# Indirect gathers that leave out empty slots, in a two-layer hybrid trunk step with sixteen experts

## The chip, the cores and the metric

The kernel runs on one core of a Trainium2 chip (trn2). The metric is the time of one execution on the device, in microseconds (us), lower is better. The core has five engines with queues of their own: TensorE (PE), VectorE (DVE), ScalarE (ACT), GpSimd (POOL) and SyncE (SP), and 16 DMA engines that move data between the device's memory (HBM), and the core's SBUF.

## The reference

Two streams of 128 tokens with 1024 features each (a prompt, and noisy latents) go through two layers with separate conditioning. Layer 0 mixes tokens with attention and a gated MLP, layer 1 with centred pooling. Each layer ends in a mixture of experts, which is what the change touches:

```python
def moe(h, router_w, router_b, w_gate, w_up, w_down):
    t = h.reshape(B * S, D)
    scores = jax.nn.sigmoid(jnp.einsum('td,de->te', t, router_w))
    sel = scores + router_b
    grp_score = lax.top_k(sel.reshape(-1, N_EXPERT_GROUPS, EXPERTS_PER_GROUP), TOP_K)[0].sum(-1)
    g_idx = jnp.argmax(grp_score, axis=-1)
    in_grp = (jnp.arange(N_EXPERTS) // EXPERTS_PER_GROUP)[None, :] == g_idx[:, None]
    _, e_idx = lax.top_k(jnp.where(in_grp, sel, -jnp.inf), TOP_K)
    wts = jnp.take_along_axis(scores, e_idx, axis=-1)
    wts = wts / jnp.sum(wts, axis=-1, keepdims=True)
    gates = jnp.sum(jax.nn.one_hot(e_idx, N_EXPERTS) * wts[..., None], axis=1)
    g = jnp.einsum('td,edf->tef', t, w_gate)
    u = jnp.einsum('td,edf->tef', t, w_up)
    a = jax.nn.silu(g) * u * gates[:, :, None]
    return jnp.einsum('tef,efd->td', a, w_down)
```

There are 16 experts in 4 groups, top 2 of one group, and 256 tokens in a layer (both streams). Each expert has three matrices of 1024 x 512 float32 numbers, 2 MiB each. All numbers are float32.

## The kernel before, in words

**Weights.** A ring of 9 slots of 2 MiB in SBUF takes every large weight, loaded by SP's queue in one written order (`load_pair`, L340 to L353, for the experts). The 16 experts of a layer are taken as 8 pairs (expert p and p + 8); a pair has six units: gate, gate, up, up, down, down. SP issues a unit when the slot that it goes to has been read by TensorE (`wait_expert_unit`, L335), so up to nine units are loaded or under way ahead of their use.

**Slots.** A pair has 128 slots, one for each of the 128 rows that TensorE takes at a time, 64 for each expert (or 96 and 32 where the first has over 64 tokens). `route` on VectorE (L1171 to L1258) chooses the experts, ranks each expert's tokens, and builds one-hot maps from token to slot (`one_hot`, L1260). TensorE multiplies these maps with `pick` (`slot_tables`, L586 to L594): columns 0 to 2 of `pick` hold the token's gate in three bfloat16 parts, column 3 the token's number, from the constant table (C_TOK, L86; copied at L1337). What comes out for a slot is the number of its token and its gate; for a slot without a token it is 0 and 0. The first pair's slots are made first (L1228 to L1235), the seven others later (L1249 to L1256). Three copies take the token numbers out of PSUM: L1235 (`slot_row`, int32, first pair), L1251 (`slot_tok`, float32, first pair), L1255 (`slot_tok`, the others, from which L1256 makes `slot_row`). Where an expert has more tokens than slots, an overflow branch (`overflow`, L418) computes the rest; the constant table's last columns (C_AT, L89 and L90) turn the order of slots, so that the first expert's slot 0 stands in partition 64 and the second's in partition 32.

**Gathers.** The normalized tokens `h` are written to HBM as 256 rows of 4 KB (`hd`, L406). For each pair GpSimd starts an indirect DMA (L414) that fetches, for each of the 128 partitions, the row that `slot_row` names, into `xs[p % 2]`, one of two buffers of 512 KB (one lies in `work`, one in `hT`). It waits for the slot rows, and from the third pair on for the transposes that read the buffer two pairs before. A slot without a token fetches row 0.

**A pair on TensorE** (`pair`, L687 to L735): gate projection and up projection out of the ring (`four_tiles`, L611 to L621, 64 matmuls of 512 columns each), the transposes of the next pair's gathered rows (L600), the scatter of the pair before (L636), the down projection in two halves (64 matmuls together). The scatter multiplies the pair's output rows with a map of slot to token and gate (`scatter_map`, L1305): it compares `slot_tok` with 0 to 255 and multiplies with `slot_gate`, so that a slot whose gate is 0 adds nothing.

The order around the change is written out by hand. On TensorE the first pair's slot table, then weights for other layers' modulation (layer 0) or zeroing (layer 1), then the slot tables of the other seven pairs (L591, through `before`, L737), the accumulators' zeroing in layer 0 (L548), the first transposes (L600), and pair 0. On GpSimd's queue stand, in a layer, the two writes of `h` and the eight gathers.

Of the kernel before, what the change touches and what calls it, by code (L numbers as in the profile page):

```python
# [26 lines left out]
ALU = mybir.AluOpType  # L27
# [3 lines left out]
P = 128  # L31
D = 1024
KD = D // P
NS = 2
# [26 lines left out]
C_TOK = C_PART + NPART - 1  # L61
# [4 lines left out]
def constant_table():  # L66

    t = np.zeros((P, C_N), np.float32)
    i = np.arange(P)
    t[:, C_ID:C_ID + P] = np.eye(P)  # L70
    t[:, C_UP:C_UP + P] = i[:, None] < i[None, :]
    t[:, C_ONE:C_ONE + P] = 1.0
    for g, w in enumerate(WINDOWS):
        lo = np.clip(i - w // 2, 0, P)
        hi = np.clip(i - w // 2 + w, 0, P)
        band = ((i[:, None] >= lo[None, :]) & (i[:, None] < hi[None, :])) / (hi - lo)[None, :].astype(np.float32)
        t[:, C_POOL + g * P:C_POOL + (g + 1) * P] = band - np.eye(P)
    for s in range(NS):
        t[:, C_SEL + s * P:C_SEL + (s + 1) * P] = ((i % 32 < 2 * NPART) & (i % 2 == s))[:, None]
    for part in range(1, NPART):  # L80
        t[:, C_PART + part - 1] = -(i % 32 >= 2 * part).astype(np.float32)
    t[:, C_CMP:C_CMP + NE] = (i % 32)[:, None] == np.arange(NE)[None, :]
    t[:, C_IOTA:C_IOTA + NTILE * CAP] = np.arange(NTILE * CAP)
    t[:, C_RANK:C_RANK + 16] = 16 - np.arange(16)
    t[:, C_RANK + 16:C_RANK + 20] = 4 - np.arange(4)
    t[:, C_TOK:C_TOK + NS] = i[:, None] + P * np.arange(NS)  # L86


    t[:, C_AT:C_AT + P] = (i + CAP) % P  # L89
    t[:, C_AT + P:C_AT + P + CAP] = (np.arange(CAP) + CAP // 2) % CAP  # L90
    inv = np.float32(10000.0) ** (-np.arange(16, dtype=np.float32) / 16)
    for half, pos in enumerate((i // GRID_W, i % GRID_W)):
        ang = pos.astype(np.float32)[:, None] * inv[None, :]
        for part, sign in ((0, -1.0), (1, 1.0)):
            c = half * 32 + part * 16
            t[:, C_COS + c:C_COS + c + 16] = np.cos(ang)
            t[:, C_SIN + c:C_SIN + c + 16] = sign * np.sin(ang)
    return t


NPAIR = NE // 2
# [34 lines left out]
def trunk_kernel(nc, x_prompt, x_sample, cache_k, cache_v, c, c_ctx, norm1_g, norm2_g, w_ada, b_ada,  # L136
# [5 lines left out]
    with ExitStack() as ctx:  # L142
        def sb(name, shape, dt=F32):
            return ctx.enter_context(nc.sbuf_tensor(name, shape, dt))

        def sem(name):
            return ctx.enter_context(nc.semaphore(name))
# [18 lines left out]
        slot_tok = sb("slot_tok", [P, NPAIR])  # L166
        slot_gate = sb("slot_gate", [P, NPAIR])
        slot_row = sb("slot_row", [P, NPAIR], I32)
# [10 lines left out]
        bank = [ctx.enter_context(nc.psum_tensor(f"bank{i}", [P, 512], F32)) for i in range(8)]  # L179
# [89 lines left out]
        slots_psum, rows_ready, h_out = sem("slots_psum"), sem("rows_ready"), sem("h_out")  # L269
        xs_in = [sem("xs_in0"), sem("xs_in1")]  # L270
# [23 lines left out]
        def tile_count(per_tile, l, u, q, start=1):  # L294


            return OVF_TILES * per_tile * u + (OVF_TILES * per_tile * (NE + 1) * l + per_tile * q + start)

        @block.sync
        def _(eng):  # L300
# [12 lines left out]
            def unit(name):  # L313
                i, _, before = UNIT[name]
                kind, u = name
                if before:
                    wait_used(before)
                elif i == 4:
                    eng.wait_ge(att_ready, 2)
                    eng.wait_ge(o_psum, 2)  # L320
                    eng.wait_ge(state_out, 32)
                if kind == "pool":
                    dst = slot(i, 2048).rearrange("p (m n) -> p m n", m=8)
                    eng.dma_start(dst, pool_v).then_inc(w_landed[i], 16)
                    return
                if kind == "ada":
                    rows, cols = 2 * (u % 4), 2048 * (u // 4 % 3)
                    eng.dma_start(slot(i).rearrange("p (k n) -> p k n", k=2),
                                  ada_v[u // 12, :, rows:rows + 2, cols:cols + 2048]).then_inc(w_landed[i], 16)
                    return  # L330
                src = {"win": lambda: win_v[:, :, 512 * u:512 * u + 512],
                       "wout": lambda: wout_v[:, :, 512 * u:512 * u + 512]}[kind]()
                eng.dma_start(slot(i).rearrange("p (k n) -> p k n", k=KD), src).then_inc(w_landed[i], 16)
# [6 lines left out]
            def load_pair(l, p):  # L340

                start, _, last_unit = LAYER[l]
                for j in range(PAIR_UNITS):
                    n = PAIR_UNITS * p + j
                    i = (start + n) % NSLOT
                    if n >= NSLOT:
                        wait_expert_unit(l, n - NSLOT)
                    elif last_unit[i]:
                        wait_used(last_unit[i])
                    elif l:  # L350
                        wait_expert_unit(0, NPAIR * PAIR_UNITS - NSLOT + len(second_units) + n)
                    w, k = ((w_gate, KD), (w_up, KD), (w_down, KF))[j // 2]
                    eng.dma_start(slot(i), expert_weights(w, l, p + NPAIR * (j % 2), k)).then_inc(w_landed[i], 16)  # L353
# [42 lines left out]
        @block.gpsimd  # L396
        def _(eng):
            eng.wait_ge(qk_ready, 3)
            eng.dma_start(state_k[0, 0].rearrange("t h c d -> t (h c d)"), qk[:, 0, 1, :]).then_inc(state_out, 16)
            eng.wait_ge(win_evac, 5)  # L400
            eng.dma_start(state_v[0, 0].rearrange("t h d -> t (h d)"), vv[:, 0, :]).then_inc(state_out, 16)
            eng.wait_ge(state_out, 32)
            for l in range(2):
                for s in range(NS):
                    eng.wait_ge(h_ready, 4 * (2 * l + 1) + 2 * s + 2)
                    eng.dma_start(hd[s * P:(s + 1) * P, :], h[:, s, :]).then_inc(h_out, 16)  # L406
                eng.wait_ge(h_out, 32 * (l + 1))
                for p in range(NPAIR):
                    eng.wait_ge(rows_ready, 2 * l + 1 + (p > 0))
                    if p == 1:  # L410
                        eng.wait_ge(ovf_pe, tile_count(OVF_PE, l + 1, 0, 0))
                    if p >= 2:
                        eng.wait_ge(xgT_psum, NPAIR * l + p - 1)
                    eng.indirect_dma_start(xs[p % 2], None, hd,  # L414
                                           bass.IndirectOffsetOnAxis(ap=slot_row[:, p:p + 1], axis=0)
                                           ).then_inc(xs_in[p % 2], 16)

        def overflow(eng, own, per_tile, l, tile, landed=(), before=lambda: None):  # L418

# [656 lines left out]
        def _(eng):  # L1076
            steps = [0]

            def chain(ins):

                steps[0] += 1
                ins.then_inc(dve_step, 1)
                eng.wait_ge(dve_step, steps[0])
# [87 lines left out]
            def route(l):  # L1171
# [60 lines left out]
                eng.tensor_scalar(of_b[:, :], counts[0:1, 0:NPAIR], CAP + 0.5, None, ALU.is_lt)  # L1232
                chain(eng.tensor_tensor(cf, counts[0:1, :], room[0:1, :], ALU.subtract))
                eng.wait_ge(slots_psum, 2 * l + 1)
                eng.tensor_copy(slot_row[:, 0:1], bank[5][:, 3:4]).then_inc(rows_ready, 1)  # L1235
                chain(eng.tensor_scalar(cf, cf, 0.0, None, ALU.max))
                chain(eng.tensor_reduce(cm, cf, axis=AX_X, op=ALU.max))
                chain(eng.tensor_scalar(cw, cf, cm, None, ALU.is_equal))
# [9 lines left out]
                    split(4)  # L1248
                one_hot(0, 1, NPAIR - 1)  # L1249
                one_hot(1, 1, NPAIR - 1).then_inc(S_ready, 1)  # L1250
                eng.tensor_copy(slot_tok[:, 0:1], bank[5][:, 3:4])  # L1251
                eng.tensor_reduce(slot_gate[:, 0:1], bank[5][:, 0:3], axis=AX_X, op=ALU.add)
                eng.wait_ge(slots_psum, 2 * l + 2)
                rest_v = bank[4][:, 4:4 * NPAIR].rearrange("p (n c) -> p n c", c=4)
                chain(eng.tensor_copy(slot_tok[:, 1:NPAIR], rest_v[:, :, 3]))  # L1255
                eng.tensor_copy(slot_row[:, 1:NPAIR], slot_tok[:, 1:NPAIR]).then_inc(rows_ready, 1)  # L1256
                eng.tensor_reduce(slot_gate[:, 1:NPAIR], rest_v[:, :, 0:3], axis=AX_X, op=ALU.add).then_inc(routed, 1)
                eng.wait_ge(routed, l + 1)  # L1258
# [1 line left out]
            def one_hot(half, q, n):  # L1260

                e = NPAIR * half + q
                wide = P - CAP * half
                shape = [P, NS, n, wide]
                slot_of = rt[:, 192:224].rearrange("p (s e) -> p s e", s=NS)
                return eng.tensor_tensor(S[half][:, :, q:q + n, :],  # L1266
                                         slot_of[:, :, e:e + n].unsqueeze(3).broadcast_to(shape),
                                         col(C_AT + P * half, wide).unsqueeze(1).unsqueeze(1).broadcast_to(shape),
                                         ALU.is_equal)
# [82 lines left out]
            for i in range(4):  # L1352
                t, s = i // 2, i % 2
# [30 lines left out]
            for g, (s, b0, heads) in enumerate(((0, 0, 4), (1, 2, 2), (1, 4, 2))):  # L1384
                eng.wait_ge(score_psum, g + 1)
                h0 = 2 if g == 2 else 0
                for cm in range(2):
                    chain(eng.tensor_reduce(mx[:, s, cm, h0:h0 + heads],
                                            bank[b0 + cm][:, :].rearrange("p (h t) -> p h t", h=heads),
                                            axis=AX_X, op=ALU.max))  # L1390
# [72 lines left out]
```

## Time and profile before

| what | us |
|---|---|
| median of 3 runs | 790.14 |
| lowest and highest of them | 786.01 and 790.98 |
| the profiled execution, in all | 785.47 |
| its span, from the first to the last instruction | 783.6 |
| PE busy in it | 651.8 (83%) |
| DVE, ACT, POOL busy in it | 189.7, 101.1, 18.9 |

All rows further down are of the one profiled execution, with times from its span's start. In the profile's page the span is cut into 40 equal slices of 19.6 us, one digit each, in tenths. A stretch's row gives busy us of each engine with the number of instructions in parentheses, the granted TensorE clock as a share of full speed, the busy share of the 16 DMA engines and the GB/s that they moved. In rows of the timeline the first two numbers are start and duration in us, and the bracket says how long the engine stood idle ahead of it and what ended that. `L414` is line 414 of the kernel. HBM was read at 281.55 MB in all.

### The profile page before, as it was taken

The page shows a single profiled execution, that of the slowest core. Times are in us where ns is not written, and L with a number is a line of the kernel's source. Part 1 is how long each engine was busy: PE and PEld are TensorE (multiplying, and loading weights), DVE is VectorE, ACT ScalarE, POOL GpSimd, SP SyncE. Part 2 cuts the span into 40 slices and gives each one's busy share as a digit, 9 for nine tenths or more (in the row PEclk, how much of TensorE's full clock was granted, in tenths as well). Part 3 has the DMA queues.
Part 4 walks back from the last instruction along what each step waited for, and adds up shares of the span by engine and source line. Part 5 has one row for each costly group of instructions (what it writes and reads, how often), then busy time and mean ns, then how long its engine had stood idle before and what let it go on. Part 6 is the DMA issues. An engine that isn't in the chain of part 4 may idle for free.

```text
span 783.6 us, 10551 instructions
## 1 busy us (share of the span) xinstructions
PE 651.8 (83%) x4444; PEld 245.0 (31%) x4447; DVE 189.7 (24%) x509; ACT 101.1 (13%) x202; POOL 18.9 (2%) x26
## 2 busy tenths in 40 slices
PE   3499999798749999889898988343999999888985
PEld 0054445333223333223233224122333332332321
DVE  0457106327630101000010027664000100100103
ACT  0110106212020000000000012211001000000001
POOL 0000000000000000000000000001000000000000
PEclk9689999999859999999999999655999999999998
DMA  8989435979999999999999999962699999999961
GB/s 341 372 317 392 187 125 195 423 305 417 432 401 426 426 426 427 427 427 425 430 427 427 424 416 421 424 283 68 244 422 427 425 424 428 427 427 427 428 258 54
DMA packets 35802, 286.00 MB, mean 365 GB/s; under 512 B 4100, under 2 KB 5892, under 8 KB 17316
## 3 DMA queue, kind: packets, MB, share of 16 engines
q1 hardware_dynamic: 32132, 272.12, 83.5%
q0 software_dynamic: 3040, 11.01, 3.7%
q10 hardware_dynamic: 576, 2.10, 0.7%
q8 instruction: 40, 0.66, 0.3%
q14 instruction: 14, 0.11, 0.0%
HBM read 281.55 MB, written 3.67 MB: 364 GB/s over the span
## 4 chain that ended last, share of the span: by engine, by line
PE 58%; DMA 25%; DVE 12%; issue 3%; ACT 1%; SPq 0%; DVEq 0%; ACTq 0%
PE bank L619 31%; DMA ring<-in_w_up_dram 16%; PE bank L769 9%; PE bank L636 5%; DMA ring<-in_w_gate_dram 4%; DMA ring<-in_w_ada_dram 4%; PE bank L843 3%; PE bank L491 2%; PE bank L600 2%; DVE h L1134 1%; DVE x L1152 1%; DVE work L1146 1%; PE bank L535 1%; DVE h L1120 1%; DVE hT L1266 1%
## 5 line engine op out<-in xcount | busy, mean ns | idle before, releaser
L619 PE MATMUL bank<-ring,work 128*32 128x512 f32 (+1 forms) x3072 | 352.4, 616 | 32.4 <-DMA ring<-in_w_up_dram 20.5
L619 PEld LDWEIGHTS bank<-ring,work 128*32 128x32 f32 x3072 | 100.5, 113 | 279.8 <-issue 279.8
L1317 DVE TENSOR_TENSOR work<-work,bank 128x512 f32<-128x512 f32 x16 | 11.0, 688 | 258.6 <-PE bank L619 258.6
L769 PE MATMUL bank<-ring,hT 128*128 128x512 f32 x160 | 71.0, 606 | 0.8 <-ACT hT L937 0.8
L491 PE MATMUL bank<-ring,condT 128*32 128x512 f32 x384 | 53.2, 696 | 21.3 <-DMA ring<-in_w_ada_dram 20.7
L636 PE MATMUL bank<-hT,work 128*128 128x512 f32 x128 | 60.2, 596 | 1.8 <-DVE hT L1321 1.8
L907 ACT ACTIVATE work<-bank 128x512 f32<-128x512 f32 x53 | 31.0, 597 | 234.4 <-PE bank L600 136.9
L1321 DVE COPY hT<-bank 128x512 f32<-128x512 f32 x16 | 11.1, 692 | 159.7 <-PE bank L619 159.7
L769 PEld LDWEIGHTS bank<-ring,hT 128*128 128x128 f32 x160 | 31.0, 195 | 39.7 <-issue 39.7
L971 ACT ACTIVATE work<-bank 128x512 f32<-128x512 f32 x16 | 9.6, 597 | 162.2 <-PE bank L619 162.2
L636 PEld LDWEIGHTS bank<-hT,work 128*128 128x128 f32 x128 | 22.2, 192 | 21.5 <-issue 21.5
L843 PE MATMUL bank<-ring,hT 128*128 128x512 f32 x64 | 28.7, 599 | 0.0
L491 PEld LDWEIGHTS bank<-ring,condT 128*32 128x32 f32 x384 | 12.2, 120 | 51.0 <-issue 35.9
L506 PE MATMUL bank<-modp,sel_b 32*128 32x512 bf16 x48 | 10.4, 457 | 20.4 <-DVE work L1146 8.7
L591 PE MATMUL bank<-pick,hT 128*128 128x4 bf16 (+1 forms) x64 | 5.8, 191 | 19.2 <-issue 15.5
L535 PE MATMUL bank<-tab,h 128*128 128x128 f32 x64 | 12.4, 353 | 9.6 <-DVE h L1137 9.6
L1146 DVE TENSOR_TENSOR work<-bank,work 128x512 f32<-128x512 f32 x16 | 11.1, 691 | 37.1 <-ACT work L907 36.7
L907 ACT ACTIVATE hT<-bank 128x512 f32<-128x512 f32 x16 | 9.6, 597 | 74.3 <-PE bank L619 74.3
L843 PEld LDWEIGHTS bank<-ring,hT 128*128 128x128 f32 x64 | 11.8, 190 | 14.5 <-issue 14.5
L937 ACT ACTIVATE hT<-bank 128x512 f32<-128x512 f32 x16 | 9.2, 595 | 44.6 <-PE bank L535 44.3
L535 PEld LDWEIGHTS bank<-tab,h 128*128 128x128 f32 x64 | 10.3, 206 | 14.6 <-DVE h L1137 11.9
L1017 ACT ACTIVATE ring<-bank 128x512 f32<-128x512 f32 x10 | 6.0, 598 | 55.7 <-PE bank L769 55.7
(184 smaller groups left out, 358.9 us busy)
## 6 DMA issues: line engine op xcount, KB each, us to landing
ring<-in_w_gate_dram SPq DMA_DIRECT2D x32, 2048.0 KB, 29.6
ring<-in_w_up_dram SPq DMA_DIRECT2D x32, 2048.0 KB, 31.1
ring<-in_w_down_dram SPq DMA_DIRECT2D x32, 2048.0 KB, 30.3
ring<-in_w_ada_dram SPq DMA_DIRECT2D x24, 2048.0 KB, 17.2
ring<-in_w_in_dram SPq DMA_DIRECT2D x5, 2048.0 KB, 20.7
ring<-in_w_out_dram SPq DMA_DIRECT2D x2, 2048.0 KB, 9.6
h_rows<-h POOLq DMA_DIRECT2D x4, 512.0 KB, 9.8
gam<-in_norm_g_dram ACTq DMA_DIRECT2D x3, 512.0 KB, 10.2
```

The source lines that it names most:

```text
L491: mm(bank[ADA_BANK[b]][32 * g:32 * g + 32, :], condT[:, k, :], w[:, g, :], start=k == 0, stop=False, skip_group_check=True)
L506: return mm(out, sel_b[32 * g:32 * g + 32, s * P:(s + 1) * P], modp[32 * g:32 * g + 32, (3 * l + u // 4) % 4, :], start=True, stop=True)
L535: last = nc.tensor.transpose(bank[4 + j][:, kk * P:(kk + 1) * P], h[:, s, 4 * j + kk::KD], ident)
L600: last = nc.tensor.transpose(bank[6 + k // 4][:, (k % 4) * P:(k % 4 + 1) * P], src[:, k::KD], ident)
L619: last = mm(out[c0:c1, :], lhs[:, k, c0:c1], w[:, width * k + first:width * k + first + 512], start=k == 0, stop=k == nk - 1, skip_group_c ...
L636: last = mm(bank[2 * s + q][:, :], STg[n % 2][:, s, :], ysb[:, q, :], start=False, stop=False, skip_group_check=True)
L769: last = mm(bank[i % 2][:, :], hT[:, k, s * P:(s + 1) * P], w[:, k, :], start=k == 0, stop=k == KD - 1)
L843: last = mm(bank[ri][:, :], hT[:, k, s * P:(s + 1) * P], w[:, k, :], start=k == 0, stop=k == KD - 1)
L907: return eng.activation(dst, b[:, cols], ACT.Copy)
L1146: ins = eng.tensor_tensor(tmp, bank[ri % 4][:, :], gate[:, ri % 2, :], ALU.mult)
L1317: eng.tensor_tensor(act, act, bank[5][:, :], ALU.mult).then_inc(act_ready, 1)
L1321: eng.tensor_copy(ysb[:, 1, :], bank[7][:, :]).then_inc(y_dve, 1)
```

## The change

The token's number in the constant table is lowered by 256, so that tokens have -256 to -1; where the number is taken out of PSUM, 256 is added. A slot with a token has 0 to 255 as before, and one without has 256. The indirect DMA gets a bound of 255 and is told that an index beyond it is no error: such a row isn't fetched, and the slot's partition of `xs` keeps what it held. In the scatter's map a number of 256 equals none of 0 to 255.

```diff
-    t[:, C_TOK:C_TOK + NS] = i[:, None] + P * np.arange(NS)
+    t[:, C_TOK:C_TOK + NS] = i[:, None] + P * np.arange(NS) - NS * P
...
                     eng.indirect_dma_start(xs[p % 2], None, hd,
-                                           bass.IndirectOffsetOnAxis(ap=slot_row[:, p:p + 1], axis=0)
-                                           ).then_inc(xs_in[p % 2], 16)
+                                           bass.IndirectOffsetOnAxis(ap=slot_row[:, p:p + 1], axis=0),
+                                           bounds_check=NS * P - 1, oob_is_err=False).then_inc(xs_in[p % 2], 16)
...
                 eng.wait_ge(slots_psum, 2 * l + 1)
-                eng.tensor_copy(slot_row[:, 0:1], bank[5][:, 3:4]).then_inc(rows_ready, 1)
+
+                eng.tensor_scalar(slot_row[:, 0:1], bank[5][:, 3:4], float(NS * P), None, ALU.add).then_inc(rows_ready, 1)
...
-                eng.tensor_copy(slot_tok[:, 0:1], bank[5][:, 3:4])
+                eng.tensor_scalar(slot_tok[:, 0:1], bank[5][:, 3:4], float(NS * P), None, ALU.add)
...
-                chain(eng.tensor_copy(slot_tok[:, 1:NPAIR], rest_v[:, :, 3]))
+                chain(eng.tensor_scalar(slot_tok[:, 1:NPAIR], rest_v[:, :, 3], float(NS * P), None, ALU.add))
```

## Rows read from the trace of the kernel before

**Rows 1.** The page's slices: DMA share in tenths, GB/s.
```profile
DMA  8989435979999999999999999962699999999961
GB/s 341 372 317 392 187 125 195 423 305 417 432 401 426 426 426 427 427 427 425 430 427 427 424 416 421 424 283 68 244 422 427 425 424 428 427 427 427 428 258 54
```

**Rows 2.** Busy time by stretch, with clock, DMA share and GB/s last.
```profile
303.00:445.00 142.00, 126.88 (x996) 41.50 (x1000) 10.58 (x18) 10.75 (x18) 1.87 (x2) 0.95 1.01 427
...
655.00:750.00 95.00, 84.03 (x660) 27.92 (x654) 7.18 (x12) 7.76 (x13) 0.94 (x1) 0.96 1.01 427
```

**Rows 3.** PE's waits for weights in both expert loops (total us, times, longest).
```profile
PE bank L619 <- DMA ring<-in_w_up_dram: 20.5, 9, 2.9
...
PE bank L619 <- DMA ring<-in_w_gate_dram: 5.5, 4, 2.1
```

**Rows 4.** The chain (first two rows), and PE's timeline behind two waits.
```profile
251.43 20.81 PE bank L619 x192
...
277.23 20.74 PE bank L619 x192
...
443.09 7.07 PE L619 MATMUL bank<-ring,work 128*32 x64 [1.74 <-DMA ring<-in_w_up_dram]
...
749.37 8.66 PE L619 MATMUL bank<-ring,work 128*32 x64 [2.71 <-DMA ring<-in_w_up_dram]
```

**Rows 5.** The page's DMA queues: packets, MB, share of 16 engines.
```profile
q0 software_dynamic: 3040, 11.01, 3.7%
```

**Rows 6.** POOL's timeline: gathers, first and last of each stretch that counts, and two more.
```profile
214.08 0.99 POOL L414 DMA_INDIRECT work<-h_rows,slot_row  x1 [18.98 <-DVE slot_row L1235]
226.34 0.97 POOL L414 DMA_INDIRECT hT<-h_rows,slot_row  x1 [11.27 <-DVE slot_row L1256]
...
363.83 0.94 POOL L414 DMA_INDIRECT hT<-h_rows,slot_row  x1 [30.75 <-PE bank L600]
...
533.88 0.98 POOL L414 DMA_INDIRECT work<-h_rows,slot_row  x1 [17.20 <-DVE slot_row L1235]
...
564.75 0.94 POOL L414 DMA_INDIRECT hT<-h_rows,slot_row  x1 [18.38 <-PE bank L600]
...
667.40 0.94 POOL L414 DMA_INDIRECT hT<-h_rows,slot_row  x1 [26.72 <-PE bank L600]
```

**Rows 7.** Stretches of 1 us at the end of the last weights.
```profile
753.00:754.00 1.00, 1.00 (x13) 0.25 (x9) 0.00 (x0) 0.00 (x0) 0.00 (x0) 1.00 0.99 410
...
757.00:758.00 1.00, 1.00 (x13) 0.16 (x5) 0.00 (x0) 0.00 (x0) 0.00 (x0) 1.00 0.31 131
758.00:759.00 1.00, 1.00 (x7) 0.52 (x4) 0.69 (x1) 0.00 (x0) 0.00 (x0) 1.00 0.00 0
```

**Rows 8.** Groups of VectorE instructions by line: busy us, mean ns.
```profile
L1305 DVE TENSOR_SCALAR work<-tab,slot_tok,slot_gate 128x256 f32<-128x256 f32 x16 | 6.5, 405 | 2.9 <-issue 2.9
L1255 DVE COPY slot_tok<-bank 128x7 f32<-128x7 f32 x2 | 0.3, 165 | 9.6 <-PE bank L591 9.6
L1232 DVE TENSOR_SCALAR of_b<-bank 1x8 int32<-1x8 f32 x2 | 0.3, 154 | 0.1
```

**Rows 9.** Gathers' landings (layer 0's first, layer 1's first, all); what uses them.
```profile
DMA to landing us min/median/max: 5.6/5.6/5.6
...
DMA to landing us min/median/max: 4.4/4.4/4.4
...
DMA to landing us min/median/max: 4.4/10.7/14.2
...
227.28 0.85 PE L600 MATMUL bank<-tab,work 128*128 128x128 f32 x3
...
248.79 1.10 PE bank L600 x8
...
542.78 1.92 PE bank L600 x8
```

## The prediction

> **What bounds the kernel now.** I read four views, from coarse to fine. First the page's slices [rows 1]: the DMA engines are nearly full in slices 10 to 25 and again from slice 29 to the last but one, at 424 to 430 GB/s in most of them, and idle in between. The lowest is slice 27, counted from 0 (529 to 549 us, 68 GB/s), where layer 1 routes its tokens. The stretches say the same with sharper edges [rows 2]: 1.01 of the DMA engines' time from 303 to 445 us (layer 0's experts) and from 655 to 750 us (layer 1's), both at 427 GB/s. Second, TensorE's waits in the two expert loops [rows 3]: it stands for up and gate weights 9 + 4 times, 20.5 + 5.5 = 26.0 us, and no row of that view has it wait for a gathered token. Third, the rhythm [rows 4]: in the early pairs, fed from a full ring, one pair takes TensorE 277.23 - 251.43 = 25.8 us. A pair's transfers are six units of 2 MiB and one gather of 128 rows of 4 KB, together 12.58 + 0.52 = 13.11 MB, and at 427 GB/s that is 30.7 us. So each expert loop starts bound by TensorE and ends bound by the transfers; the last wait of layer 0 ends at 443.09 us, that of layer 1 at 749.37 us. What is behind the second is a fixed tail.
>
> So the question is how many bytes leave the DMA engines ahead of those two moments, in a stretch in which the engines are full.
>
> **What the change removes.** A layer routes 256 tokens to 2 experts each: 512 rows. Its 8 gathers fetch 8 x 128 = 1024 slots. No instruction of the overflow branch stands in the trace, so all 512 sit in slots, and exactly 512 slots are empty. Before, an empty slot fetches row 0. After, its index is 256, beyond the bound of 255. If the row then isn't moved, 512 x 4096 B = 2.10 MB a layer go, on average 64 rows or 0.262 MB in a gather, half of it.
>
> Price of half a gather: 0.262 MB at 427 GB/s is 0.61 us. By the queue's own time [rows 5] it is a little more: the software queue takes 3.7% of 783.6 us = 29.0 us for 11.01 MB, 2.63 us a MB, so 0.69 us.
>
> How many count [rows 6]: all 8 gathers of layer 0 (8 rows like these, 214.08 to 363.83 us) are issued while the engines are full and land ahead of 443.09 us. In layer 1 the first three, from 533.88 us on, run while the engines are nearly idle (slice 27 [rows 1]) and take nothing from the weights; the five from 564.75 to 667.40 us count. So 13: 8 x 0.61 = 4.9 us in layer 0 and 5 x 0.61 = 3.1 us in layer 1, 8.0 us; by the queue's own time 13 x 0.69 = 9.0 us.
>
> Can TensorE follow? It has 26.0 us of waits for weights [rows 3], over three times the 8.0. The early pairs can't go faster, but they only start the queue; the waits are all behind them. So what is saved on the weights' way reaches the end, and what is late next is still a weight, not TensorE.
>
> **Whether the average is what counts.** A unit of weights is usable when the slowest of 16 DMA engines has delivered its part. The last us of layer 1's stream show that the engines don't finish together [rows 7]: the share is 0.99 in 753 to 754 us, falls to 0.31 in 757 to 758, and only then is 0. Engines that are done don't take over the rest, so what an engine owes stays with it. The gather's rows are dealt by partition, and the filled slots aren't spread over the partitions: the constant table puts the first expert's tokens at partition 64 and up, the second's at 32 and up and then from 0. A partition at the front is filled in nearly every gather, one at the back rarely. The reference's router on its own inputs gives 12 to 70 tokens for an expert in layer 0 and 18 to 43 in layer 1. So the engine that serves the front partitions saves less than half, and after the change it decides. Bounds: 0 us if an engine serves front partitions alone, 8.0 us (9.0 by the other price) if every engine gets the same share. The engines end up to 4 us apart now [rows 7], so part of an uneven saving is absorbed by engines that had finished early: nearer to the even end than to zero. I take the middle between the half-way point (4.0) and the even end (8.0): 6.0 us.
>
> The Trainium skill, page "DMA: Bandwidth & Descriptors", section "The descriptor swizzle", says which engine serves which partitions in a transfer to 128 partitions: four neighbours and the four 32 above them. By that rule and the router's counts the engine of partitions 0 to 3 and 32 to 35 would still move 47 of 64 rows in layer 0, and 29 of 40 in the five gathers that count in layer 1: it alone would save 4.3 us, as an estimate from that page. No row of this trace shows single engines.
>
> **What it adds.** Three vector instructions a layer become add-a-constant instead of copy [rows 8]. The largest of the copies takes 165 ns, the nearest tensor-scalar from PSUM to int32 takes 154 ns, and the largest tensor-scalar on these tiles (128x256) 405 ns. Two of the three (L1235, L1255) are on the way to a gather and to the expert loop's start. Taken: 0; at most 2 x 0.25 us x 2 layers = 1.0 us. The constant table changes in values only. The bounds check itself is work of GpSimd's software, which no row shows. Its cover [rows 6, 9]: the second gather of layer 0 is issued at 226.34 and used at 248.79 us, 22 us later, and the others behind the first have at least 19 us, where the slowest landing of all takes 14.2 us. The first one of each layer has less: in layer 0 issued at 214.08, landed 5.6 us later at 219.7, used at 227.28 us; in layer 1 issued at 533.88, landed 4.4 us later at 538.3, used at 542.78 us. That is 7.6 and 4.4 us of cover. Below it the check costs nothing; it may as well make them land sooner with half the rows, which gains nothing either, since in both layers other work of TensorE (the slot tables of L591, in layer 0 the zeroing of L548) ends last there. TensorE's clock: 64 matmuls behind a wait take 7.07 us at 443.09, but 8.66 us at 749.37 [rows 4]. Shorter waits may turn that either way: 1.6 us, taken as 0.
>
> **Sum.** -6.0 us on the profiled execution's 785.47 us (span 783.6), so 779.5. That execution is at the low end of the runs shown (786.01 to 790.98); against their median of 790.14 it is 784.1 us, 0.8% less. A measurement of this kernel tells about 1% (7.9 us) from no change, and the runs alone lie 0.6% apart.
>
> **Rivals.**
> First, an even saving: every engine gives up its half. For it: the filled slots of two experts lie in two different halves of the partitions, and skipped rows might be taken out before they are dealt. Against it: the fronts are fixed. 8.0 to 9.0 us, 782.1 to 781.1.
> Second, nothing is saved: either a slot beyond the bound still costs its packet, moved to nowhere or as a row dropped on the way, or one engine serves only fronts. For it: the software queue's packets are prepared one per slot today, and a bound needn't change that. Against it: an index out of bounds has no source to read. 0 us, 790.1.
> Third, on the other side, the check makes the gather's preparation long: GpSimd walks 128 indices one by one, and the first gather of each layer outlasts its cover. 1.2 of the 4.4 us in layer 1 [rows 9] are the 512 KB at full rate, so some 3.2 us are preparation now. With x us added, the first gathers cost (x - 7.6) + (x - 4.4), against 6.0 saved: slower than before from x = 9.0. If x is 13.2, four times the 4.4 us in all, that is 14.4 - 6.0 = 8.4 us, 798.5. Against it: a compare with a bound is little beside computing an address, and the instruction itself takes 0.94 us [rows 6].
>
> **How the numbers follow.** Uneven saving 0.53, even 0.25, nothing saved 0.17, long preparation 0.05. The likeliest gives 784.1, its own range 782.2 to 787.1 (3 to 7.9 us). The range reaches to the even case at its higher price with 2 us for the runs' scatter, 779.0, and to nothing saved with 1 us for the vector instructions, 791.1. Faster by over 1%: about two thirds of the even case and a little of the uneven one by clock or scatter, 0.24. Slower by over 1%: 0.04. The rest, 0.72, is within 1%.
>
> **What would show it.** The software queue's bytes should fall from 11.01 to about 6.8 MB with about 1,000 packets fewer; unchanged bytes mean the second rival. TensorE's waits for weights should shrink by about 6 us over both loops. The stretch with 0 to 1 of the DMA share at the end of the stream should grow longer than 4 us if engines save unevenly, and stay as it is if evenly. The first transposes of gathered rows (L600) should start at once after the slot tables in both layers; a wait there, released by the gather, is the third rival. I am wrong if the bytes go and the last waits (443.09, 749.37 us) still end at the same distance from the loop's start.

## The result, and the profile after

The changed kernel takes 780.81 us (median of 6 runs, 777.38 to 782.19) where the kernel before took 787.19 (6 runs, 786.01 to 790.98). The ratio is 0.9904, 95% interval 0.988 to 0.9929: by that ratio, which is of the means, about 7.5 us less, between 5.6 and 9.4 (the medians lie 6.4 us apart). The forecast was 6.0 us less. The 784.1 of the prediction stood on a median of 790.14 over three runs; from 787.19 the same 6.0 us would have led to 781.2, so most of the distance to 780.81 comes from the base, not from the terms of the sum.

The page of the changed kernel: total packets, the software queue, and the expert loop's matmuls (busy, mean ns, idle before and what ended most of it). Below it the packets and the matmuls on the page of before.

```profile
span 775.2 us, 10569 instructions
...
DMA packets 35802, 281.81 MB, mean 364 GB/s; under 512 B 5124, under 2 KB 6916, under 8 KB 17316
...
q0 software_dynamic: 3040, 6.82, 2.4%
...
L619 PE MATMUL bank<-ring,work 128*32 128x512 f32 (+1 forms) x3072 | 346.3, 608 | 30.5 <-DMA ring<-in_w_up_dram 18.5
```

```profile
DMA packets 35802, 286.00 MB, mean 365 GB/s; under 512 B 4100, under 2 KB 5892, under 8 KB 17316
...
L619 PE MATMUL bank<-ring,work 128*32 128x512 f32 (+1 forms) x3072 | 352.4, 616 | 32.4 <-DMA ring<-in_w_up_dram 20.5
```

The bytes went as forecast: 11.01 MB [rows 5] became 6.82, 4.19 MB or 1024 rows of 4 KB. The packets did not: 3040 before, 3040 after. The page of before counts 4100 packets under 512 B, this one 5124, exactly 1024 more. A left-out row is still a packet, only a very small one. The trace's records of single packets on this queue say how small: 1024 more of 4 bytes, about 9 ns each, in the place of 1024 of 4096 bytes, which took 171 ns on average before.

TensorE's waits in the expert loops (total us, times, longest):

```profile
PE bank L619 <- DMA ring<-in_w_up_dram: 18.5, 8, 4.0
...
PE bank L619 <- DMA ring<-in_w_gate_dram: 5.7, 5, 2.8
```

They shrank from 26.0 [rows 3] to 24.2, only 1.8 us, while the program gained four times that. In this pair of traces the rest of the gain shows as less busy time of the same 3072 matmuls: 346.3 us, where the page of before has 352.4. Busy and idle time together went from 352.4 + 32.4 = 384.8 to 346.3 + 30.5 = 376.8 us. How a stretch fed by transfers divides into matmul time (at either clock) and waits differs from execution to execution: the three traces with nothing left out have 26.0, 36.6 and 29.7 us of such waits. So one pair of traces can't give the saving by its waits alone.

The two ends of the weights' stream, with the issue rows that start them. SyncE's queue (SPq) issues the first transfers after its pause at 171.80 us ahead of layer 0, and at 552.59 us the first one of layer 1's loop; the trace of before has 172.16 and 556.11. TensorE's timeline gives the last wait for up weights in each layer. The changed kernel, then the kernel before (SPq), then the changed kernel's matmuls:

```profile
171.80 6.47 SPq L328 DMA_DIRECT2D ring<-in_w_ada_dram  x5
...
552.59 0.33 SPq L353 DMA_DIRECT2D ring<-in_w_up_dram  x1
```

```profile
172.16 6.47 SPq L328 DMA_DIRECT2D ring<-in_w_ada_dram  x5
...
556.11 0.33 SPq L353 DMA_DIRECT2D ring<-in_w_up_dram  x1
```

```profile
439.57 7.07 PE L619 MATMUL bank<-ring,work 128*32 x64 [1.74 <-DMA ring<-in_w_up_dram]
...
742.62 7.07 PE L619 MATMUL bank<-ring,work 128*32 x64 [1.71 <-DMA ring<-in_w_up_dram]
```

Layer 1: 742.62 - 552.59 = 190.03 us. Before, the last wait ends at 749.37 [rows 4]: 749.37 - 556.11 = 193.26. So layer 1 became 3.23 us shorter. Layer 0: 439.57 - 171.80 = 267.77, before 443.09 - 172.16 = 270.93, 3.16 us shorter. And the 64 matmuls behind the last wait take 7.07 us here, 8.66 before [rows 4]: a further 1.6 us less.

What hides the gathers still hides them. POOL's timeline, then PE's at the start of layer 1's loop, then a group of VectorE by line (us busy, mean ns | idle before):

```profile
213.81 1.05 POOL L414 DMA_INDIRECT work<-h_rows,slot_row  x1 [19.07 <-DVE slot_row L1236]
...
532.07 1.04 POOL L414 DMA_INDIRECT work<-h_rows,slot_row  x1 [17.28 <-DVE slot_row L1236]
```

```profile
537.54 2.49 PE L591 MATMUL bank<-pick,hT 128*128 128x4 bf16 x28 [6.58 <-issue]
...
539.96 1.97 PE L600 MATMUL bank<-tab,work 128*128 128x128 f32 x8
```

```profile
L1256 DVE TENSOR_SCALAR slot_tok<-bank 128x7 f32<-128x7 f32 x2 | 0.3, 166 | 8.5 <-PE bank L591 8.5
```

The indirect instruction takes up to 1.05 us where the same two took 0.99 and 0.98 [rows 6]. Layer 1's first transposes (L600) follow the slot tables (L591) at once. The largest of the copies took 165 ns [rows 8]; the add in its place takes 166.

### The profile page after: what moved, and what is told of

It reads as the page before. It is cut to its first block, busy times and chain, and to the rows that moved or that the text cites. A ratio compares the mean times of both kernels' runs of the same rounds, so it can differ in the third digit from the quotient of the medians.

```text
span 775.2 us, 10569 instructions
## 1 busy us (share of the span) xinstructions
PE 647.8 (84%) x4446; PEld 246.8 (32%) x4447; DVE 189.9 (25%) x509; ACT 100.8 (13%) x202; POOL 19.7 (3%) x26
## 2 busy tenths in 40 slices
DMA packets 35802, 281.81 MB, mean 364 GB/s; under 512 B 5124, under 2 KB 6916, under 8 KB 17316
## 3 DMA queue, kind: packets, MB, share of 16 engines
q0 software_dynamic: 3040, 6.82, 2.4%
## 4 chain that ended last, share of the span: by engine, by line
PE 55%; DMA 28%; DVE 12%; issue 3%; ACT 1%; SPq 0%; DVEq 0%; ACTq 0%
PE bank L619 28%; DMA ring<-in_w_up_dram 16%; PE bank L769 9%; DMA ring<-in_w_gate_dram 7%; PE bank L636 5%; DMA ring<-in_w_ada_dram 4%; PE bank L843 3%; PE bank L491 3%; PE bank L600 2%; DVE h L1134 1%; DVE x L1152 1%; DVE work L1146 1%; DVE h L1120 1%; PE bank L535 1%; PE bank L891 1%
## 5 line engine op out<-in xcount | busy, mean ns | idle before, releaser
L619 PE MATMUL bank<-ring,work 128*32 128x512 f32 (+1 forms) x3072 | 346.3, 608 | 30.5 <-DMA ring<-in_w_up_dram 18.5
L591 PE MATMUL bank<-pick,hT 128*128 128x4 bf16 (+1 forms) x64 | 5.8, 190 | 18.6 <-issue 14.4
L535 PEld LDWEIGHTS bank<-tab,h 128*128 128x128 f32 x64 | 9.9, 204 | 14.7 <-DVE h L1137 11.9
```

Source lines behind the costliest of these rows:

```text
L535: last = nc.tensor.transpose(bank[4 + j][:, kk * P:(kk + 1) * P], h[:, s, 4 * j + kk::KD], ident)
L619: last = mm(out[c0:c1, :], lhs[:, k, c0:c1], w[:, width * k + first:width * k + first + 512], start=k == 0, stop=k == nk - 1, skip_group_c ...
```

## The experiments

Each was timed beside the kernel before; ratios are to it, with 95% intervals. "Layer 1's length" is from SyncE's first issue of up weights in the loop to the end of the last wait for up weights, as just worked out. In the expectations, theory A is that the slowest DMA engine decides, theory B that only the sum of bytes counts.

**Does the saving come from rows not moved?** The bound stays, and the index is capped at 255, so that an empty slot fetches the last row. The same edit in all three adds (the ends of the lines):

```diff
-float(NS * P), None, ALU.add)
+float(NS * P), float(NS * P - 1), ALU.add, ALU.min)
```

> The changed kernel with the index of an empty slot held at 255 (a minimum in the same three vector instructions), so that the bound stands and nothing is beyond it: every slot is fetched, empty ones from row 255. The software queue's bytes are back at 11.0 MB. If all of the gain comes from rows not moved (theories A and B alike): ratio 1.000, within 0.002. If the check or the vector instructions cost something of their own: over 1.002. If row 0 had been slow to read for so many engines: under 0.998.

Measured: 1.0006 [0.9983, 1.0029], median 788.51 us. The queue is back to its old bytes:

```profile
q0 software_dynamic: 3040, 11.01, 3.6%
```

Layer 1's length is 193.04 us, as before. Bound, add and clipped index together cost and gain nothing that can be measured, within 0.3%; the gain is the rows.

**Do the engines save unevenly?** This was the step on which the forecast turned, so it got two opposite edits. One deals the slots so that every engine has nearly the same number of filled ones:

```diff
-    t[:, C_AT:C_AT + P] = (i + CAP) % P
-    t[:, C_AT + P:C_AT + P + CAP] = (np.arange(CAP) + CAP // 2) % CAP
+    s = np.arange(CAP)
+    deal = 32 * (s // 32) + 4 * ((s % 32 + 4 * (s // 32)) % 8) + s % 32 // 8
+    t[:, C_AT + CAP + deal] = s
+    t[:, C_AT:C_AT + CAP] = CAP + np.arange(CAP)
+    t[:, C_AT + P + (deal + 32) % CAP] = s
```

> The changed kernel with another order of slots over partitions (only the constant table's C_AT columns differ): within a block of 32 partitions, slot s goes to partition 4*(s mod 8) + s/8, and the second block starts four groups further. The same rows are left out. Theory A, the slowest DMA engine decides and rows are dealt by partition: with an even deal every engine gives up nearly half, so layer 0 gains a further 1.5 to 2.5 us and layer 1 up to 1 us over the changed kernel, 5 to 7 us for the whole saving there turning into 7.5 to 9; ratio to the kernel before 0.986 to 0.989. By the Trainium skill (DMA: Bandwidth & Descriptors, The descriptor swizzle) and the router's counts the fullest engine would move 36 of 64 rows in layer 0 and 21 of 40 in layer 1's five late gathers, where the changed kernel has 47 and 29. Theory B, only the sum of bytes counts: as the changed kernel, 0.990.

> The interleaved kernel again, beside the changed one on one chip. From SP's first issue in layer 1's loop to the end of the last wait, the profiles so far show 193.0 to 193.3 us with nothing left out, 192.9 front-filled, 190.0 to 190.2 in the changed and the interleaved kernel alike. If the changed kernel's own deal costs nothing there (its fullest engine is one that had finished early): same ratio as the changed kernel within 0.003, 0.989 to 0.992, and 190.0 us. If the even deal is worth 1.5 us or more in layer 0: at least 0.002 below the changed kernel.

The other fills the first expert's slots group by group in the upper 64 partitions, each group of eight slots in four neighbours and the four 32 above them. As many rows are left out in each gather as in the changed kernel; only the partitions they belong to differ.

```diff
-    t[:, C_AT:C_AT + P] = (i + CAP) % P
+    s = np.arange(CAP)
+    t[:, C_AT + CAP + 4 * (s // 8) + s % 4 + 32 * (s % 8 // 4)] = s
+    t[:, C_AT:C_AT + CAP] = CAP + np.arange(CAP)
```

> The changed kernel with the first expert's slots in an order that fills eight partitions (four neighbours and the four 32 above them) before the next eight; the second expert's as before. The same number of rows is left out. Theory A: if those eight partitions belong to one DMA engine, that engine gives up nothing, so the last wait in each expert loop comes as late as in the kernel before or up to 2 us earlier where that engine had been ahead: ratio 0.996 to 1.001. Theory B: 0.990 as the changed kernel.

And that order with the cap of the first experiment, so that its slots are dealt alike but nothing is left out:

> The front-filled order of slots with the index held at 255, so nothing is left out: the control for the front-filled kernel. Theory A: the order of slots alone costs nothing, ratio 1.000 within 0.003, and the DMA share at the end of layer 1's stream falls within 4 us as in the kernel before. If the order itself costs time: over 1.003.

Measured: dealt evenly 0.9897 [0.986, 0.9935] and, the same kernel again, 0.9914 [0.9883, 0.9945]: no different from the changed kernel, as theory B has it. Filled from the front 0.9966 [0.9946, 0.9986], as theory A has it; that order with nothing left out 1.0012 [0.9989, 1.0035]. So the order alone costs nothing, and with it two thirds of the saving go, though the software queue moves 6.82 MB in it as well. The end of TensorE's waits in the front-filled kernel:

```profile
556.33 0.33 SPq L355 DMA_DIRECT2D ring<-in_w_up_dram  x1
```

```profile
749.22 8.77 PE L621 MATMUL bank<-ring,work 128*32 x64 [4.27 <-DMA ring<-in_w_up_dram]
```

Layer 1's length is 192.89 us: of the 3.2 us, 0.3 are left. Stretches of 1 us at the end of the weights' stream show why (clock, DMA share and GB/s last). Filled from the front:

```profile
750.00:751.00 1.00, 1.00 (x9) 0.23 (x4) 0.00 (x0) 0.00 (x0) 0.00 (x0) 0.52 0.85 360
751.00:752.00 1.00, 1.00 (x12) 0.38 (x8) 0.00 (x0) 0.00 (x0) 0.00 (x0) 0.50 0.69 295
...
754.00:755.00 1.00, 1.00 (x16) 0.35 (x12) 0.00 (x0) 0.00 (x0) 0.00 (x0) 1.00 0.23 98
...
757.00:758.00 1.00, 1.00 (x13) 0.16 (x5) 0.00 (x0) 0.00 (x0) 0.00 (x0) 1.00 0.08 33
758.00:759.00 1.00, 1.00 (x3) 0.52 (x4) 0.69 (x1) 0.00 (x0) 0.00 (x0) 1.00 0.00 0
```

Dealt evenly:

```profile
750.00:751.00 1.00, 1.00 (x16) 0.31 (x12) 0.00 (x0) 0.00 (x0) 0.00 (x0) 1.00 0.92 393
751.00:752.00 1.00, 1.00 (x16) 0.23 (x8) 0.00 (x0) 0.00 (x0) 0.00 (x0) 1.00 0.54 229
...
753.00:754.00 1.00, 1.00 (x4) 0.47 (x3) 0.25 (x1) 0.00 (x0) 0.00 (x0) 1.00 0.31 131
754.00:755.00 1.00, 1.00 (x6) 0.66 (x5) 0.00 (x0) 0.15 (x1) 0.00 (x0) 1.00 0.00 0
```

The changed kernel:

```profile
747.00:748.00 1.00, 1.00 (x16) 0.34 (x12) 0.00 (x0) 0.00 (x0) 0.00 (x0) 1.00 0.88 360
748.00:749.00 1.00, 1.00 (x12) 0.27 (x8) 0.00 (x0) 0.00 (x0) 0.00 (x0) 1.00 0.77 328
...
751.00:752.00 1.00, 1.00 (x7) 0.76 (x6) 0.00 (x0) 0.00 (x0) 0.00 (x0) 1.00 0.04 16
752.00:753.00 1.00, 1.00 (x4) 0.48 (x3) 0.00 (x0) 0.60 (x1) 0.00 (x0) 1.00 0.00 0
```

Filled from the front, the share takes about 8 us to fall from full to 0, with 0.08 of 16 engines, little more than one, in the last two. Dealt evenly it takes 4 us, in the changed kernel 5, in the kernel before 4 [rows 7]. The traces' records of single packets show it directly. In the front-filled kernel at most three packets are under way at a time in the last 3.1 us of the stream, and one alone in the last 1.6. In the kernel before there are still eight 1.5 us ahead of the end and four 0.2 us ahead of it; in the changed kernel eight at 1.4 and four at 0.9 us. Three is also the number of the edit's groups of eight that are full in all five late gathers of layer 1, since their first experts have 24 tokens or more by the reference's router. An engine's part does stay with it, and the slowest decides; but in layer 1 the changed kernel's own deal is as good as the even one.

**Layer by layer.** The cap in one layer only: `float(NS * P - (l != 0))` leaves out rows in layer 0 alone, `(l != 1)` in layer 1 alone, in the place of `float(NS * P - 1)` above.

> The changed kernel with the index held at 255 in layer 1 alone, so rows are left out in layer 0 only. Theory A (slowest engine): 2 to 3 us of the gain, ratio 0.996 to 0.9975. Theory B (bytes): 8 x 0.61 = 4.9 us, ratio 0.9938.

> The changed kernel with the index held at 255 in layer 0 alone, so rows are left out in layer 1 only. Theory A (the slowest engine decides): in the profiles with rows left out in layer 1 (the changed kernel, the interleaved one) the distance from the loop's first matmul to the last wait's end is 198.4 to 198.6 us against 202.1 to 202.8 us in those without, so 4 us; the tail behind that wait is 32.6 us in those two and 34.1 to 34.3 us in the other four, which may add 1.6. Ratio 0.993 to 0.995. If the gains of the two layers don't add (the first layer's is given back between the layers): the whole gain of the changed kernel, 0.990.

> Rows left out in layer 1 only, again. If the two layers' savings add: layer 0 alone measured 0.9972, the changed kernel 0.990 to 0.992, so 0.993 to 0.995 is due here. If the first result (0.9982, 0.9964 to 1.0) was no chance: 0.998 again, and the savings don't add.

Measured: layer 0 alone 0.9972 [0.9948, 0.9995], layer 1 alone 0.9982 [0.9964, 1.0] and, the same kernel again, 0.9954 [0.993, 0.9978]. With the second of these the two add up to 0.74%, with the first to 0.46%; the changed kernel has 0.8 to 1.0%. With the second the savings add within the intervals; with the first, which fell outside what was expected of it, they hardly do. The lengths of layer 1 say it better for that layer: 190.09 and 190.02 us with its rows left out, 193.17 with layer 0's alone. By its ratio layer 0 alone gains 2.2 us, between 0.4 and 4.1: that leaves out the 4.9 us of its bytes and takes in the 2 to 3 us of theory A.

**Does a left-out row cost anything?** All of layer 1's indices lie beyond the bound (parts of the lines).

```diff
-slot_row[:, 0:1], bank[5][:, 3:4], float(NS * P), None, ALU.add)
+slot_row[:, 0:1], bank[5][:, 3:4], float(NS * P * (1 + 2 * l)), None, ALU.add)
...
-eng.tensor_copy(slot_row[:, 1:NPAIR], slot_tok[:, 1:NPAIR])
+eng.tensor_scalar(slot_row[:, 1:NPAIR], slot_tok[:, 1:NPAIR], float(NS * P * 2 * l), None, ALU.add)
```

> The changed kernel with all indices of layer 1 beyond the bound, so that its gathers fetch nothing and layer 1's experts work on what the buffers held (their part of the result is left out; routing and all else stay). A row left out costs its DMA engine nothing: the five late gathers were 40 rows on each engine in the kernel before, 40 x 0.16 = 6.4 us, so the distance to layer 1's last wait is 196 us (202.6 before, 198.6 in the changed kernel), ratio 0.985 to 0.988. A row left out still costs a third of a row or more: no shorter than in the changed kernel, 198.5 us, ratio 0.990.

Measured: 0.9875 [0.9848, 0.9902], median 777.32 us.

```profile
q0 software_dynamic: 3040, 4.73, 1.7%
```

```profile
555.94 0.33 SPq L353 DMA_DIRECT2D ring<-in_w_up_dram  x1
```

```profile
743.05 7.07 PE L619 MATMUL bank<-ring,work 128*32 x64 [1.72 <-DMA ring<-in_w_up_dram]
```

Layer 1's length is 187.11 us, 6.15 less than before. At 0.61 us for half a gather, five whole ones are 6.1. So the second half is worth about as much as the first, and the packets that stay cost nothing that shows.

**The changed kernel again**, unaltered, to size the gain:

> The changed kernel unaltered, on the same chip as the other three. Both theories: ratio 0.990, within 0.002; distances of 208 and 198.6 us from each loop's first matmul to the end of its last wait, and a tail of 32.6 us if the faster tail belongs to the change, 34.2 if it was chance.

> The changed kernel a third time: ratio 0.990 to 0.992; 190.0 to 190.2 us from SP's first issue in layer 1's loop to the end of the last wait. The tail behind that wait was 32.6 us in one profile and 34.3 in another; if it is chance either may come.

Measured: 0.9916 [0.9892, 0.994] and 0.9911 [0.9876, 0.9946]. The mean of the three ratios is 0.9910, 7.1 us.

## Why the prediction was right or wrong

**The bound, and the count of gathers: as predicted.** All lengths of layer 1, in us, over thirteen traces: nothing left out 193.26 (before), 193.04, 193.17, 193.11; half left out 190.03 (the changed kernel), 189.97, 190.09, 190.20, 190.11, 190.00, 190.02; filled from the front 192.89; all left out 187.11. By their means, nothing, half and all left out lie 3.1 and 2.9 us apart, and each group lies within 0.25 us. Five gathers at 0.61 us were to give 3.1 us. These lengths start behind the three hidden gathers and so can't show what those give. From layer 0's last wait to layer 1's first issue, which holds them, it is 113.0 to 117.2 us with nothing left out in layer 1 and 112.8 to 115.1 with rows left out: nothing clear of the scatter. All 16 gathers at 0.61 us would be 9.8 us, outside the 5.6 to 9.4 of the first measurement.

Layer 0's lengths, from SyncE's restart, scatter more: nothing left out 270.7 to 274.1 us (five traces, mean 272.3), half left out as the changed kernel does it 267.2 to 270.9 (five traces, mean 268.4). That is 3.9 us where the even price was 4.9; with this scatter the difference isn't settled. From the first issue of expert weights (L353) instead, the means are 245.0 with nothing left out, 240.9 in the changed kernel's deal, 239.4 dealt evenly (239.1 and 239.7) and 242.7 filled from the front. By that start the even deal would be worth 1.5 us more in layer 0, by SyncE's restart 0.2 us. So whether layer 0 pays for its uneven deal stays open.

**The step that missed its size: the discount for uneven engines, 8.0 to 6.0.** The mechanism was real: the front-filled kernel shows that the same bytes, left out on the wrong engines, gain 0.3 instead of 3.2 us in layer 1. But in layer 1 the kernel's own deal isn't such a case. Layer 1 saves the whole 3.2 us, and the even deal, 189.97 and 190.11 us, has no more. "The engine that serves the front partitions saves less than half, and after the change it decides" is what failed there. Why the front engine costs nothing here is argued, not shown: in the kernel before the engines end up to 4 us apart [rows 7], so its surplus may fit into the time by which it had been early. The measured 7.1 to 7.5 us lie nearer to the first rival's 8.0 than to 6.0; their interval, 5.6 to 9.4, takes in both. By bytes alone 13 x 0.61 = 8.0 us is the better sum. By layers it is 3.2 + 3.9 = 7.1, and with the tail's 1.2 below 8.3, more than was measured; layer 0 and the stretch between the layers scatter by several us from trace to trace, so the parts don't add up more closely than that. That 6.0 came out near is partly luck: it was a middle chosen between two bounds, too low for layer 1, and a gain of the tail came in that had been priced at 0.

The Trainium skill, "DMA: Bandwidth & Descriptors", section "The descriptor swizzle", gave the partitions by which the front-filled kernel was built, and the loss of its saving agrees with that rule. The 4.3 us that the prediction worked out by the rule for the changed kernel was too low against 7.1 to 7.5. Its part in layer 1, 11 of 40 rows, an estimate of 1.7 us at 0.61 us for four rows of an engine, stands against 3.1 us between the groups of traces there. If the rule holds in the changed kernel as well, its fullest engine must have ended 1.4 us ahead of the last one before the change; no run shows which engine ends when.

**The tail, priced at 0 with 1.6 us either way.** The last 64 matmuls take 7.07 us in six of the eight traces in which layer 1's rows are left out without filling from the front, and 8.7 to 8.8 in the other two, both of them kernels that gave 7.07 in another execution. In the four traces with nothing left out in layer 1 and in the front-filled one they take 8.5 to 8.8. On average over these thirteen traces that is some 1.2 us of gain beside the bytes, not promised in a single execution. The rows of the front-filled kernel show what it is: in 750 to 753 us the granted clock is 0.50 to 0.52, the lower level of 1.2 GHz, behind a wait of 4.27 us. In the changed kernel the wait there is 1.71 us and every stretch shown has 1.00. The length of that wait alone doesn't decide it: in the third run of the changed kernel the wait is 2.72 us and the matmuls still take 7.07.

**What was costed at nothing: nothing shows.** The adds, the bound and the longer instruction have 1.0006 together, with an interval of 0.3% (2.3 us) either way. The first gather of layer 0 lands after 10.3 us in the changed kernel and after 4.5 to 13.2 in the others; with nothing left out in layer 0 the landings are 5.6, 5.9, 11.9, 10.1 and 5.2, so the bound isn't what makes them long. Once, at 13.2, TensorE waited 0.34 us for it. The third rival (long preparation) has no sign in any trace.

**The second rival, nothing saved, was half true.** Its mechanism, that a slot beyond the bound still has its packet, is what the unchanged 3040 packets show. Its price was wrong: the packet takes about 9 ns where the row took 171, and with a whole layer's rows left out no cost shows.

**The signs.** Two of those named beforehand were poor ones. "About 1,000 packets fewer" failed though the bytes went. "The waits should shrink by about 6 us" failed in the pair of traces (1.8), because a shorter stretch can take its gain out of slow matmuls as well as out of waits. Averaged over three traces each it comes out, with 26.0, 36.6 and 29.7 us where nothing is left out against 24.2, 24.7 and 25.2 in the changed kernel: 6.1 us less, though the first three lie 10.6 us apart. The fall of the DMA share at the stream's end grew from 4 to 5 us, the sign of an uneven saving, and yet the length of layer 1 lost nothing by it. The distance from the loop's start to the last wait, named as the sign that would refute, is what carried the verdicts on layer 1.

**Two loose readings, on which nothing rested.** After layer 1's routing the DMA engines are full from slice 29 to slice 37, not to the last but one, which moves 258 GB/s [rows 1]. And the cover of layer 1's first gather is 542.78 - 538.3 = 4.5 us, not 4.4.

## What to carry to other kernels

Where a stretch is bound by transfers, price rows that an indirect gather leaves out by their bytes at the stretch's rate, count only the gathers that run beside full engines, and expect the small packets that remain to cost next to nothing (about 9 ns each here). Then look at which DMA engine each left-out row belongs to: an order that fills one engine's partitions first can lose most of the saving with the same bytes gone. Judge such a change by the distance from a queue's first issue to the last wait that it feeds, since totals of waits mix with the clock.

## What the runs showed that I had not expected

A row beyond the bound stays a packet (3040 in every kernel) and drops into the class under 512 B: 1024 more in the changed kernel. With all 1024 rows of layer 1 beyond the bound the layer took 6.15 us less, the full price of the five gathers that run beside full engines.

The landing of one and the same gather, layer 0's first, varies from 4.5 to 13.2 us between executions whether rows are left out or not. In the five traces with layer 0's rows left out by the changed kernel's deal, layer 0's length rises with it, from 267.2 us at 4.9 to 270.9 at 13.2; in the five with nothing left out there it doesn't. Whether one causes the other isn't shown.

The length of layer 1's loop, from first issue to last wait, repeats within 0.25 us from trace to trace, where the whole time of one kernel varies by 4.8 us (777.38 to 782.19): this stretch is a far finer scale than the kernel's time. Layer 0's length is not; it scatters by up to 3.6 us within a group.
